# Coefficients of the dilated groups three slots on, and the groups scaled on VectorE instead of GpSimd

**Trace summary.** One profiled execution on the slowest core, in us unless ns is written; L12 is line 12 of the kernel. 1 busy time (PEld: TensorE's weight loads), 2 busy tenths in 40 slices (PEclk: granted clock), 3 DMA queues, 4 the chain that ended last, 5 costly groups with the idle time before them and its releaser, 6 DMA issues.

```text
span 448.1 us, 6292 instructions
## 1 busy us (share of the span) xinstructions
PE 436.6 (97%) x2417; PEld 378.6 (84%) x2417; DVE 197.6 (44%) x332; ACT 193.6 (43%) x392; POOL 171.7 (38%) x109
## 2 busy tenths in 40 slices
PE   7899999999999999899999999999999999999995
PEld 7689998899889988898888888888888888888885
DVE  3931244222213233868656754746006074083434
ACT  6743553335324453457746554442333353233111
POOL 3645342234243323654487552436335445300000
PEclk9999999999999999999999999999999999999999
DMA  8862252034302253123322022133222273320421
GB/s 293 272 187 95 94 142 92 6 95 129 104 4 97 95 152 99 46 95 86 104 94 95 0 72 73 51 128 102 95 72 94 94 259 109 131 89 0 142 94 47
DMA packets 39404, 46.21 MB, mean 103 GB/s; under 512 B 3640, under 2 KB 35408, under 8 KB 39376
## 3 DMA queue, kind: packets, MB, share of 16 engines
q1 hardware_dynamic: 36928, 45.62, 31.5%
q10 hardware_dynamic: 2448, 0.21, 0.4%
HBM read 39.48 MB, written 2.15 MB: 93 GB/s over the span
## 4 chain that ended last, share of the span: by engine, by line
PE 94%; DVE 3%; ACT 2%; DMA 1%; issue 0%; DVEq 0%; ACTq 0%
PE ps L753 20%; PE ps L757 20%; PE ps L754 20%; PE ps L797 4%; PE ps L799 4%; PE ps L798 4%; PE ps L873 3%; PE ps L958 3%; PE ps L956 3%; PE ps L957 3%; PE ps L853 3%; PE ps L900 3%; PE ps L890 2%; PE ps L856 2%; ACT squares L993 1%; DMA xs<-in_x 1%
## 5 line engine op out<-in xcount | busy, mean ns | idle before, releaser
L670 POOL TENSOR_TENSOR w_lo<-raw,w_hi 128x1024 fp32r<-128x1024 f32 (+1 forms) x59 | 137.8, 2337 | 181.3 <-ACT w_hi L973 181.2
L753 PE MATMUL ps<-hT_hi,w_hi 128*128 128x512 f32 x336 | 135.5, 403 | 1.8 <-DVE hT_lo L1190 1.8
L757 PE MATMUL ps<-hT_lo,w_hi 128*128 128x512 f32 x336 | 131.2, 391 | 0.0
L754 PE MATMUL ps<-hT_hi,w_lo 128*128 128x512 f32 x336 | 131.2, 390 | 0.0
L757 PEld LDWEIGHTS ps<-hT_lo,w_hi 128*128 128x128 f32 x336 | 63.1, 188 | 13.6
L753 PEld LDWEIGHTS ps<-hT_hi,w_hi 128*128 128x128 f32 x336 | 63.2, 188 | 11.9 <-POOL w_hi L697 2.0
L754 PEld LDWEIGHTS ps<-hT_hi,w_lo 128*128 128x128 f32 x336 | 63.3, 188 | 10.0
L973 ACT CAST w_hi<-raw 128x1024 fp32r<-128x1024 f32 (+1 forms) x59 | 60.2, 1020 | 19.1 <-PE ps L757 16.3
L797 PE MATMUL ps<-w_hi,hT_hi 128*128 128x256 f32 x160 | 45.9, 287 | 0.0
L799 PE MATMUL ps<-w_lo,hT_hi 128*128 128x256 f32 x160 | 44.7, 279 | 0.0
L798 PE MATMUL ps<-w_hi,hT_lo 128*128 128x256 f32 x160 | 44.7, 279 | 0.0
(11 more groups left out here) (140 smaller groups left out, 634.0 us busy)
## 6 DMA issues: line engine op xcount, KB each, us to landing
raw<-in_w_in SPq DMA_DIRECT2D x25, 1024.0 KB, 5.0
raw<-in_w_out SPq DMA_DIRECT2D x4, 1024.0 KB, 4.8
KTs<-KTs SPq DMA_DIRECT2D x12, 256.0 KB, 3.4
xs<-in_x SPq DMA_DIRECT2D x4, 512.0 KB, 4.7
raw<-in_w_pb SPq DMA_DIRECT2D x4, 512.0 KB, 4.3
res<-in_x SPq DMA_DIRECT2D x4, 512.0 KB, 4.1
out<-weighted SPq DMA_DIRECT2D x8, 256.0 KB, 2.1
raw<-in_w_in SPq DMA_DIRECT2D x2, 512.0 KB, 8.0
```

Of the source, the lines that this page charges most:

```text
L670: nc.gpsimd.tensor_tensor(ring(w_lo, n, kt), src, ring(w_hi, n, kt).bitcast(F32), ALU.subtract).then_inc(lo_ready, 1)
L753: pe.matmul(out, wh, hh, start=(k == 0), stop=False)
L754: pe.matmul(out, wl, hh, start=False, stop=False)
L757: return pe.matmul(out, wh, hl, start=False, stop=(k == kts - 1))
```

**Timings so far.**

| what | value |
|---|---|
| time, median of 3 runs | 450.45 us (449.96 to 452.22) |
| time of the profiled execution | 449.96 us |
| its span in the trace | 448.1 us |
| PE busy | 436.6 us, 97% |
| DVE busy | 197.6 us, 44% |
| ACT busy | 193.6 us, 43% |
| POOL busy | 171.7 us, 38% |
| granted TensorE clock, mean | 0.998 of full speed |

**Reference program.**

```python
def dilated_band_attention(q, k, v, window, dilation, slopes):
    # each query attends to keys t, t-d, ..., in bands of `window`; 4 heads a group
    ...
    m = jnp.max(s, axis=-1, keepdims=True)
    p = jnp.exp(s - m)
    den = jnp.sum(p, axis=-1)
    o = jnp.einsum('bhrnqk,bhrnkd->bhrnqd', p, vv) / den[..., None]
    lse = m[..., 0] + jnp.log(den)
    ...
    return o, lse

def hybrid_layer(x, norm_g, w_in, b_merge, w_pa, w_pb, w_out):
    B, S, _ = x.shape                                  # 1, 512, 1024
    h = rmsnorm(x, norm_g)
    proj = jnp.einsum('bsd,dc->bsc', h, w_in)          # 6656 columns
    offs = [int(o) for o in np.cumsum(SPLIT_SIZES)[:-1]]
    a_qkv, z_a, b_qkv, z_b, r_a, r_b = jnp.split(proj, offs, axis=-1)
    ...
    for g, (window, dilation) in enumerate(DIL_CONFIGS):   # (128,1), (512,4), (2048,16)
        o, lse = dilated_band_attention(a_qkv[:, :, g, 0], a_qkv[:, :, g, 1], a_qkv[:, :, g, 2],
                                        window, dilation, slopes_a[g])
        outs.append(o)
        lses.append(lse)
    wts = jax.nn.softmax(jnp.stack(lses, axis=0), axis=0)
    attn_a = jnp.sum(wts[..., None] * jnp.stack(outs, axis=0), axis=0).reshape(B, S, DIL_WIDTH)
    y_a = jnp.einsum('bsc,cd->bsd', attn_a.astype(x.dtype) * jax.nn.silu(z_a), w_pa)
    ...
    attn_b = moba_attention(b_qkv[:, :, 0], b_qkv[:, :, 1], b_qkv[:, :, 2],
                            alibi_slopes(MOBA_HEADS)).reshape(B, S, MOBA_WIDTH)
    y_b = jnp.einsum('bsc,cd->bsd', attn_b.astype(x.dtype) * jax.nn.silu(z_b), w_pb)
    merged = (jax.nn.sigmoid(r_a + b_merge[:D_MODEL]) * y_a
              + jax.nn.sigmoid(r_b + b_merge[D_MODEL:]) * y_b)
    return x + jnp.einsum('bsd,de->bse', merged, w_out)

# reference(): one such layer, then rmsnorm(x, final_g)
```

**Modification.** The coefficients are begun in slot 26 and ended in slot 27 (before: 23 and 24). The three scalings go from GpSimd to VectorE, one each at the end of slots 27, 28 and 29 (before: slots 29 and 30 of GpSimd's order, two slots behind its own weights). The transposes of the scaled outputs move one slot ahead (29 to 34 instead of 30 to 35). The gates' products move to the end of slots 34, 35 and 36 (before: the start of 36 and 37), and their high and low parts to slots 35, 36 and 37, the low ones to the slot's end. ScalarE issues the stores of the statistics at the end of their slots, and their loads at the end of slot 25 instead of early in slot 23.

```diff
--- before.py
+++ after.py
@@ -270,14 +270,13 @@
 
 
 MISC = []
-COEF = scores_slot(NDIL * HU - 1) + 2
-SCALED = [COEF + 6, COEF + 6, COEF + 7]
-MISC += [(COEF + 7 + 2 * g + c, (c, g)) for g in range(NDIL) for c in range(2)]
+COEF = scores_slot(NDIL * HU + HU - 1) - 1
+MISC += [(COEF + 3 + 2 * g + c, (c, g)) for g in range(NDIL) for c in range(2)]
 
 
 LAST_MISC = MISC[-1][0]
 GATED = [(LAST_MISC, "a", 0), (LAST_MISC, "b", 0), (LAST_MISC, "b", 1),
-         (LAST_MISC + 1, "a", 1), (LAST_MISC + 1, "b", 2), (LAST_MISC + 1, "b", 3)]
+         (LAST_MISC + 1, "a", 1), (LAST_MISC + 1, "b", 2), (LAST_MISC + 2, "b", 3)]
 
 
 def gated_in(slot):
@@ -448,7 +447,6 @@
         stats_in = sem("stats_in")
         gdif_ready = sem("gdif_ready")
         gexp_ready = sem("gexp_ready")
-        coef_ready = sem("coef_ready")
         o_scaled = sem("o_scaled")
         dil_gated = sem("dil_gated")
         gated_hi = sem("gated_hi")
@@ -705,21 +703,10 @@
                     nc.gpsimd.tensor_tensor(row, row, frec[:, h.n - NDIL * HU, i:i + 1].broadcast_to([P, n]),
                                             ALU.mult).then_inc(normed, 1)
 
-            def scale_group(g):
-                pool.wait_ge(values_taken, HU * (g + 1))
-                pool.wait_ge(coef_ready, NDIL)
-                o = o_dil[:, g, :, :].rearrange("p t (h c) -> p (t h) c", c=HD)
-                c = coef[:, TT * g:TT * g + TT, :].rearrange("p t h -> p (t h)")
-                nc.gpsimd.tensor_tensor(o, o, c.unsqueeze(2).broadcast_to([P, TT * HU, HD]),
-                                        ALU.mult).then_inc(o_scaled, 1)
-
             for n in range(1, NS):
                 if n - 2 in TURNS and HEADS[TURNS[n - 2]].kind == FULL:
                     normalise(HEADS[TURNS[n - 2]])
                 lows(n)
-                for g in range(NDIL):
-                    if n - 2 == SCALED[g]:
-                        scale_group(g)
 
 
         @block.tensor
@@ -1109,11 +1096,6 @@
                     take_step(s - 1)
                 if s + 2 < NS:
                     highs(s + 2)
-                for g in range(NDIL):
-                    if s == scores_slot(HU * g + 3) + 1:
-                        store_stats(g)
-                if s == COEF:
-                    load_stats()
                 if s == COEF + 1:
                     act.wait_ge(gdif_ready, 1)
                     nc.scalar.activation(gexp[:], gdif[:], ACT.Exp).then_inc(gexp_ready, 1)
@@ -1125,7 +1107,7 @@
                 if s >= NS - 2:
                     for k in (4, 5) if s == NS - 2 else (6, 7):
                         wo_highs(k)
-                for n in gated_in(s - 2):
+                for n in gated_in(s - 1):
                     _, w, c = GATED[n]
                     if n == 0:
                         act.wait_ge(misc_ready, len(MISC))
@@ -1142,6 +1124,11 @@
                     take_o_lows(HEADS[VALUES[s]])
                 if s in TURNS:
                     take_turns(HEADS[TURNS[s]])
+                for g in range(NDIL):
+                    if s == scores_slot(HU * g + 3) + 1:
+                        store_stats(g)
+                if s == COEF - 1:
+                    load_stats()
             merged_high(NS - 1)
 
 
@@ -1362,8 +1349,15 @@
                 link(nc.vector.reciprocal(grec[:], gtot[:]))
                 for g in range(NDIL):
                     r = slice(TT * g, TT * g + TT)
-                    nc.vector.tensor_tensor(coef[:, r, :], gexp[:, r, g, :], grec[:, r, :],
-                                            ALU.mult).then_inc(coef_ready, 1)
+                    last = nc.vector.tensor_tensor(coef[:, r, :], gexp[:, r, g, :], grec[:, r, :], ALU.mult)
+                    link(last)
+
+            def scale_group(g):
+                dve.wait_ge(values_taken, HU * (g + 1))
+                o = o_dil[:, g, :, :].rearrange("p t (h c) -> p (t h) c", c=HD)
+                c = coef[:, TT * g:TT * g + TT, :].rearrange("p t h -> p (t h)")
+                nc.vector.tensor_tensor(o, o, c.unsqueeze(2).broadcast_to([P, TT * HU, HD]),
+                                        ALU.mult).then_inc(o_scaled, 1)
 
             def merge(n):
 
@@ -1399,11 +1393,6 @@
                     take_step(s - 1)
                 if s and step_kind(s - 1) == "y":
                     merge(s - 1)
-                for n in gated_in(s - 2):
-                    gated_lows(n)
-                for n in gated_in(s - 1):
-                    _, w, c = GATED[n]
-                    (gate_dilated if w == "a" else gate_moba)(c)
                 if s == 2 * OUT_AT - 3:
                     for k in range(4):
                         wo_lows(k)
@@ -1428,6 +1417,13 @@
                     coef_begin()
                 if s == COEF + 1:
                     coef_end()
+                if COEF < s <= COEF + NDIL:
+                    scale_group(s - COEF - 1)
+                for n in gated_in(s):
+                    _, w, c = GATED[n]
+                    (gate_dilated if w == "a" else gate_moba)(c)
+                for n in gated_in(s - 1):
+                    gated_lows(n)
             merge(NS - 1)
 
             dve.wait_ge(fg_in, 16)
```

**Predicted.** TensorE, busy 97% of the span, was taken to bound the kernel. Old waits gone (-1.7), keys' wait (+0.25) and masks' wait (+0.5) summed to about -1 us: 449.5 us, between 448.0 and 451.2.

**Outcome.** Slower: a run takes 0.72% more time than it did.

| what | before | after |
|---|---|---|
| time, median of 7 runs each | 450.54 us (449.96 to 452.22) | 453.0 us (452.78 to 455.17) |
| ratio to before, 95% interval | | 1.0072 (1.0052 to 1.0091): 0.7% slower |
| span in the trace | 448.1 us | 450.9 us |
| PE busy | 436.6 us | 437.5 us |
| DVE busy | 197.6 us | 204.6 us |

The times of every kernel here, the one before included, fall in two groups about 1.6 us apart that part within the first 25 us, so the median of the lower group is given beside the median of all: 450.48 us before (20 of 31 runs), 452.89 us after (4 of 7), a difference of 2.4 us.

A forecast was written before the change was run, and what follows sets the result against it.

The forecast's parts named there:

- TensorE's two old waits: First score blocks of the first two full-attention heads, waiting for VectorE's masking: 0.47 us at 181.34, 1.21 us at 189.72.
- two small new ones: TensorE waits forecast near 221.5 (keys' bank, 0 to 0.5 us) and after 231.21 (third score block, about half a microsecond).
- the earlier gating pays nothing: Claim that moving the gates earlier gains nothing, since TensorE does not wait for them; no term in the sum.
- The gain of 1.7 us: Moving the coefficient chain three slots on should make the waits at 181.34 and 189.72 vanish or nearly so: -1.7 us.
- The keys' wait: Near 221.5 TensorE needs the keys' bank; keys done about 221.2 instead of 216.9, so a 0 to 0.5 us wait.
- The chain with the first scaling: At 215.53 VectorE runs coefficient chain and first scaling ahead of the keys' low part: 2.9 + 1.4 = 4.3 us.
- The masks' wait: Third scaling puts the next unit's first masks, at 231.21, back about 1.2 us; TensorE loses about half a microsecond.
- The rival that was named: Scalings slowed beside GpSimd's passes, giving 453 us; slower by over 0.5% had chance 0.06.
- 1.38 us: Time of a VectorE operation of the scalings' size, 128x1024, used to price each scaling moved from GpSimd.
- the waits at 221.5 and 231: TensorE's waits for the keys' bank and behind the next unit's first masks; 2 us each in the slower case.

**Why the prediction was wrong.**

The forecast was 449.5 us, no change beyond half a per cent, with TensorE's two old waits gained and two small new ones; the kernel went to 453.0 us, 1.0072 of before (1.0052 to 1.0091).

**The main cause.** The step that failed is the sentence that the earlier gating pays nothing because TensorE does not wait for it; it put the gates at nothing in the sum. It asked only what the gates could give, not what they would now stand in front of. VectorE runs in program order. The change put the gates' products and low parts at the end of slot 35, ahead of the taking of the last gate column, and that taking frees the PSUM bank of TensorE's slot 37. TensorE waited 1.97 us there, until 287.25. With the gates alone put back behind that taking in the changed kernel the wait was gone and the kernel stood 0.2 us above the one before (medians of the lower group of runs, 450.69 against 450.48 us). With the gates moved in the kernel before, and of the rest of the change only the transposes, with GpSimd's scalings, one slot earlier, the same wait of 2.0 us appeared and the time rose by 2.1 us (452.57). The whole change cost 2.4 us (452.89).

**What made it that long.** By their usual durations the gates would have fitted: two products of 0.7 us and three low parts of 0.68 us. One low part took 2.89 us, beside GpSimd's pass over the weights from 282.08 to 284.75. With one operand of the low parts read from PSUM and not from SBUF, all six took 0.68 to 0.69 us, three of them beside the same pass, the wait vanished, and the kernel took 451.0 us (lower group) where the changed one took 452.9. Both are needed: the order, and the low part that GpSimd's pass makes long. The price could be read before the change: there, too, one of the same six low parts took 2.48 us, beside a GpSimd pass, but no wait of TensorE hung on it.

```profile
L1274 DVE TENSOR_TENSOR gat_lo<-zf,gat_hi x6: 677/679/2475, 287.0 to 295.3; 128x512 fp32r<-128x512 f32 x6
```

The Trainium skill's page "SBUF — State Buffer", section "Who interferes with whom", says that a VectorE instruction with two SBUF inputs contends with a GpSimd instruction that reads SBUF, and that a VectorE instruction with at most one SBUF input outside the two-port modes does not contend. The traces agree: 2.894 us with both inputs in SBUF, at most 0.687 us with one.

**The gain of 1.7 us.** Right: both old waits, 0.47 and 1.21 us, are gone after the change. With the coefficients moved, the scalings left on GpSimd and the gates kept behind the taking of the columns, the kernel gained 1.7 us (448.80 us, ratio 0.9958, 0.9940 to 0.9976), of which the waits explain 1.4 us.

**The keys' wait, put at 0 to 0.5 us.** Mis-sized: it was 0.78 us, and the term that was off is what stands ahead of the keys. The chain with the first scaling was put at 4.3 us and took 5.5 us, from 213.99 to 219.45. The scaling was no longer than forecast; the chain was, 4.3 and not 2.9 us. Its first sum (`gsum`) took 1.03 us where it had taken 0.28, and the three coefficient products of 16 columns took 2.25 us together, one of them 1.83 us and the other two 0.17 us each, where they had taken 1.25. These all have two SBUF operands, and the long ones lie beside operations of GpSimd (212.10 to 214.86, 215.43 to 217.83), as the low part of the gates does; for them this was not tested by itself. The forecast had taken VectorE's start and TensorE's need from the clock times of the kernel before, without the gain it had just booked, but that nearly cancels: VectorE reached the chain 1.5 us sooner and TensorE stood ready 1.3 us sooner, at 220.2 (221.00 less 0.78) and not at 221.5. With 4.3 us of work from 213.99 the keys, by an estimate, would have been done at 219.7, before TensorE came.

**The masks' wait, put at 0.5 us.** Mis-sized by 0.3 us: it was 0.82 us. The first masks came at 232.59, 1.4 us later than before and not 1.2 us, with a scaling of 1.23 us ahead of them. TensorE stood ready for its third block at 232.12 (232.94 less 0.82), about when it had run that block before, at 232.04. A further 0.29 us at 207.40, behind the chain's first part, was not foreseen. With the scalings back on GpSimd, and the chain and the transposes where the change put them, the waits for the keys and for the next unit's masks were both gone, although the chain still took 4.0 us there. So the long chain alone makes neither: the keys' wait takes the long chain and the scaling behind it.

**The sum.** Of these terms -1.7 + 0.25 + 0.5 was forecast, and -1.69 + 0.78 + 0.82 + 0.29 = +0.2 us measured, which is what the kernel with the gates put back shows. The missing term was the gates' 1.97 us.

**The rival that was named.** It gave 453 us, which is the time that came, but by luck: the scalings themselves were to take two or three times 1.38 us, and the waits at 221.5 and 231 to grow to 2 us each. The scalings took 1.21 to 1.23 us each, and those waits were 0.78 and 0.82 us. Other operations of VectorE were the long ones. The 1.38 us itself was the mean of four operations of 1.21 us and one of 2.03 us, which began beside a GpSimd pass.

The waits explain 3.86 - 1.69 = 2.2 us of the 2.4 us. Where the rest comes from stays open.

**What to carry to other kernels.**

When work is moved on an in-order engine, ask what it now stands in front of, and whether the neck of the kernel waits for that, even where the moved work itself has no one waiting for it. VectorE operations on two SBUF tensors should be priced with GpSimd's passes beside them: here the same operation took 0.68 us or 2.89 us. A mean over a group hides that there are two prices; the least and the most of the group in the trace of before show them.

**What the runs showed of the hardware.**

VectorE's waiting for GpSimd shows in the profile as a long instruction and not as idle time, and it works both ways. A pass of GpSimd over the weights that takes 2.40 us took 3.59 us in the changed kernel, with a scaling of VectorE inside it:

```profile
215.43 2.40 POOL L668 TENSOR_TENSOR w_lo<-raw,w_hi 128x1024 fp32r<-128x1024 f32 x1 [0.58 <-ACT w_hi L960]
222.90 3.59 POOL L668 TENSOR_TENSOR w_lo<-raw,w_hi 128x1024 fp32r<-128x1024 f32 x1 [5.07 <-ACT w_hi L960]
```

```profile
223.02 1.21 DVE L1359 TENSOR_TENSOR o_dil<-o_dil,coef 128x1024 f32<-128x1024 f32 x1
```

The scaling kept its 1.21 us and GpSimd took 1.19 us longer, although its recorded start lies 0.12 us ahead of the scaling's. At 282.08 a pass began 0.33 us ahead of the gates' low part, and there the low part was the one that took longer. What decides which of the two waits was not tested.

TensorE's granted clock can fall in the ramp. In the trace of the changed kernel it is full throughout the ramp; in that of the kernel with the gates put back, whose edit does not touch the ramp, it is 0.82 and 0.75 between 12 and 20 us, which is part of the time at 1.2 and not 2.4 GHz:

```profile
12.00:16.00 4.00, 2.19 (x11) 0.82 1.10 349
16.00:20.00 4.00, 4.00 (x15) 0.75 0.91 282
```

By 12.04 us TensorE had waited 2.3 us in all for VectorE's scaled rows of the input, where the trace with the full clock shows 1.0 us. The order of cause and effect was not tested.
